# A mixer layer for prompt and samples: prompt's first section interleaved with the samples' last stages

### What is the reference?

```python
def mixer_layer(x, c, ...):            # x: prompt (8, 2048, 1024) and samples (128, 8, 1024)
    ada_shift, ada_scale, ada_gate = jnp.split(jax.nn.silu(c) @ w_ada + b_ada, 3, axis=-1)
    h = rmsnorm(x, g_norm) * (1.0 + ada_scale[:, None]) + ada_shift[:, None]
    p = h @ w_in
    p_shift, z_a, qk_pre, v_b, o_b, i_b, f_b, z_b, gl_a, gl_b = split_cols(p, IN_SIZES)
    ps = p_shift + mu_shift * (prev - p_shift)            # prev: the token before
    r, k, v, wl, al = split_cols(ps, SHIFT_SIZES)
    y_a, S_T = rwkv7_mix(r, k, v, wl, al, S0, ...)
    out_a = y_a * jax.nn.silu(z_a)
    ...                                                   # conv, gates
    hb, C_T, n_T, m_T = mlstm_chunkwise(q, k, v, i_pre, logf, C0, n0, m0)
    out_b = jax.nn.sigmoid(o_b) * head_rmsnorm(hb, gn_w) * jax.nn.silu(z_b)
    merged = jax.nn.sigmoid(gl_a) * (out_a @ w_up_a) + jax.nn.sigmoid(gl_b) * (out_b @ w_up_b)
    return x + ada_gate[:, None] * (merged @ w_out), states
# then y = rmsnorm(x, g_final), for prompt and samples; the states are outputs too
```

### What was edited?

- The memory of prompt is placed in two parts. `se` lies over tiles of the samples that are no longer used when the tail begins, and is free at a first mark, `Pfree`; `late` lies over those that the tail still uses, and is free at `Pbegin`.
- The samples' tail is cut into stages of its own and uses prompt's PSUM rings (`QA`, `QV`, slots of 512 columns). The list `ENTRY` interleaves them with prompt's norm, four heads, wl and two rkv projections of the first section.
- DVE sets `Pfree` after 5 memsets. The other memsets are done by GpSimd, which waits for the samples' y and states to have landed and sets `Pbegin`.
- The DMA queue waits for `Pfree`, loads prompt's first rows, then two of the samples' pieces, three of prompt's weights, the samples' last pieces, and a fourth weight. `xp`, the later weights and all else follow `Pbegin`.

```diff
     sb = Place(k.nc, SB_BASE)
     memory_both(k, sb)
-    memory_samples(k, Place(k.nc, sb.at))
-    memory_prompt(k, Place(k.nc, sb.at))
+    late = Place(k.nc, sb.at)
+    early = memory_samples(k, Place(k.nc, sb.at))
+    memory_prompt(k, late, Place(k.nc, early), early)
+    assert late.at <= early
     memory_psum(k)
 
...
+    early = sb.at
...
+def memory_prompt(k, late, se, top):
+    def sb(name, shape, dt=F32):
+        n = (2 if dt == BF16 else 4) * int(np.prod(shape[1:])) + 31
+        return (late if late.at + n <= top else se)(name, shape, dt)
+
     two = lambda n, s, dt=F32: [sb(f"{n}{i}", s, dt) for i in range(2)]
-    k.wr = [sb(f"wr{i}", (128, 2, 8, 128), BF16) for i in range(NW)]
-    k.wg = sb("wg", (128, 8, 16), BF16)
+    k.wr = [se(f"wr{i}", (128, 2, 8, 128), BF16) for i in range(NW)]
+    k.wg = se("wg", (128, 8, 16), BF16)
+    k.xh, k.xp, k.junk = [se(f"xh{i}", (128, D)) for i in range(2)], two("xp", (128, D)), [se(f"junk{i}", (128, D), BF16) for i in range(2)]
+    k.hTp = [(se if i == 0 else sb)(f"hTp{i}", (128, 8, 256), BF16) for i in range(3)]
...
+def pe_S_tg(k, gi, half):
+
+    pe, QA, hT = k.pe, k.QA, k.hTs[0]
+    if (gi, half) == (0, 0):
+        pe.wait_ge(k.RA.free, k.RA.nf)
+        pe.wait_ge(k.RV.free, k.RV.nf)
     wp = pe_piece(k, 37 + 2 * gi + 12 * half, 43 + 2 * gi + 12 * half)[:].rearrange("p (b k n) -> p b k n", k=8, n=128)
-    pb = RA.fill(pe, "gate", 0, gi, half)
+    pb = QA.fill(pe, "gate", 0, gi, half)
     for kk in range(8):
         i = mm(pe, pb[:, :], hT[:, kk, :], wp[:, :, kk, :], start=kk == 0, stop=kk == 7)
-    i.then_inc(RA.full, 1)
-    pe_piece_end(k, RA)
-
-
-def pe_tail(k):
-    pe, m, RA, RV, hT = k.pe, k.m, k.RA, k.RV, k.hTs[0]
-    for half in range(2):
-        pe.wait_ge(*(m.at("OB", 3) if half else m.at("OA", "z", 3)))
-        pb = RA.fill(pe, "oT", 0, half)
-        for k4 in range(4):
-            i = mm(pe, pb[:, k4 * 128:(k4 + 1) * 128], (k.OA if half == 0 else k.OB)[:, k4 * 128:(k4 + 1) * 128], k.ident[:])
-        i.then_inc(RA.full, 1)
-    for half in range(2):
-        pe_S_tg(k, half, 1)
-    pe.wait_ge(*RA.emptied("oT", 0, 1))
-    for half in range(2):
-        wp = pe_piece(k, 41 + 12 * half, 47 + 12 * half)[:].rearrange("p (b k n) -> p b k n", k=8, n=128)
-        for gi in range(2):
-            pb = RV.fill(pe, "up", 0, gi, half)[:, 0, :]
-            for kk in range(4):
-                i = mm(pe, pb[:, :], k.oT[:, gi * 4 + kk, :], wp[:, :, gi * 4 + kk, :], start=kk == 0, stop=kk == 3)
-            i.then_inc(RV.full, 1)
-        pe_piece_end(k, RV)
-    pe.wait_ge(*m.at("MG", 0))
-    for half in range(2):
-        pb = RA.fill(pe, "mgT", 0, half)
-        for k4 in range(4):
-            kk = half * 4 + k4
-            i = mm(pe, pb[:, k4 * 128:(k4 + 1) * 128], k.MGb[:, kk * 128:(kk + 1) * 128], k.identb[:])
-        i.then_inc(RA.full, 1)
-    pe.wait_ge(*RA.emptied("mgT", 0, 1))
-    for half in range(2):
-        wp = pe_piece(k, 61 + 4 * half, 63 + 4 * half)[:].rearrange("p (b k n) -> p b k n", k=8, n=128)
-        pb = RV.fill(pe)[:, 0, :]
-        for kk in range(8):
-            i = mm(pe, pb[:, :], k.mgT[:, kk, :], wp[:, :, kk, :], start=kk == 0, stop=kk == 7)
-        i.then_inc(RV.full, 1)
-        pe_piece_end(k, RV)
-
-
+    i.then_inc(QA.full, 1)
+    pe_piece_end(k, QA)
+
+
+def pe_S_oT(k, half):
+    pe, m, QA = k.pe, k.m, k.QA
+    pe.wait_ge(*(m.at("OB", 3) if half else m.at("OA", "z", 3)))
+    pb = QA.fill(pe, "oT", 0, half)
+    for k4 in range(4):
+        i = mm(pe, pb[:, k4 * 128:(k4 + 1) * 128], (k.OA if half == 0 else k.OB)[:, k4 * 128:(k4 + 1) * 128], k.ident[:])
+    i.then_inc(QA.full, 1)
+
+
+def pe_S_tu(k, half):
+    pe, QA, QV = k.pe, k.QA, k.QV
+    pe.wait_ge(*QA.emptied("oT", 0, 1))
+    wp = pe_piece(k, 41 + 12 * half, 47 + 12 * half)[:].rearrange("p (b k n) -> p b k n", k=8, n=128)
+    for gi in range(2):
+        pb = QV.fill(pe, "tu", 0, gi, half)
+        for kk in range(4):
+            i = mm(pe, pb[:, :], k.oT[:, gi * 4 + kk, :], wp[:, :, gi * 4 + kk, :], start=kk == 0, stop=kk == 3)
+        i.then_inc(QV.full, 1)
+    pe_piece_end(k, QV)
+
+
+def pe_S_tm4(k, half):
+    pe, m, QA = k.pe, k.m, k.QA
+    pe.wait_ge(*m.at("MG", half))
+    pb = QA.fill(pe, "mgT", 0, half)
+    for k4 in range(4):
+        kk = half * 4 + k4
+        i = mm(pe, pb[:, k4 * 128:(k4 + 1) * 128], k.MGb[:, kk * 128:(kk + 1) * 128], k.identb[:])
+    i.then_inc(QA.full, 1)
+
+
+def pe_S_to(k, half):
+    pe, QA, QV = k.pe, k.QA, k.QV
+    pe.wait_ge(*QA.emptied("mgT", 0, 1))
+    wp = pe_piece(k, 61 + 4 * half, 63 + 4 * half)[:].rearrange("p (b k n) -> p b k n", k=8, n=128)
+    pb = QV.fill(pe, "to", half)
+    for kk in range(8):
+        i = mm(pe, pb[:, :], k.mgT[:, kk, :], wp[:, :, kk, :], start=kk == 0, stop=kk == 7)
+    i.then_inc(QV.full, 1)
+    pe_piece_end(k, QV)
...
+def act_S_tg(k, gi, half):
+
+    act, m, A, QA = k.act, k.m, k.A, k.QA
+    if gi == 0:
+        act.wait_ge(*k.RV.filled("Ct0", 2, 8))
+        act.wait_ge(*m.at("Cd", 2))
+    else:
+        act.wait_ge(*m.at("sno", 3))
+    pb = QA.take(act)
+    act_f(act, (k.xo if gi else k.SGa)[:, half * 512:(half + 1) * 512], pb[:, :], AF.Sigmoid).then_inc(*A.frees(QA))
+
+
+def act_S_oT(k, half):
+    act, A, QA = k.act, k.A, k.QA
+    pb = QA.take(act)
+    act_f(act, k.oT[:, half * 4:half * 4 + 4, :].rearrange("p k t -> p (k t)"), pb[:, :], AF.Copy).then_inc(*A.frees(QA))
+
+
+def act_S_tm4(k, half):
+    act, A, QA = k.act, k.A, k.QA
+    pb = QA.take(act)
+    act_f(act, k.mgT[:, half * 4:half * 4 + 4, :].rearrange("p k t -> p (k t)"), pb[:, :], AF.Copy).then_inc(*A.frees(QA))
+
+
+def act_S_ty(k):
+    act, m, A, ssq = k.act, k.m, k.A, k.ssqs[0]
+    act.wait_ge(*m.at("xo", 0))
+    act_f(act, k.yt[:], k.xo[:], AF.Square, accum=ssq[:, 2:3]).then_inc(*A.put())
+    act.wait_ge(*A.last)
+    act_rstd(k, ssq[:, 3:4], ssq[:, 2:3], 1.0 / D, k.epsb[:, 0:1], "rsy", 0)
...
+def dve_S_tu(k, half):
+    v, V, QA, QV = k.dve, k.V, k.QA, k.QV
+    hs = slice(half * 512, (half + 1) * 512)
+    v.wait_ge(*QA.emptied("gate", 0, 1, half))
+    pb = QV.take(v)
+    tt(v, k.yt[:, hs], k.SGa[:, hs], pb[:, :], ALU.mult).then_inc(*V.frees(QV))
+    pb = QV.take(v)
+    tt(v, k.xo[:, hs], k.xo[:, hs], pb[:, :], ALU.mult).then_inc(*V.frees(QV))
+    v.wait_ge(*V.last)
+    tt(v, k.MGb[:, hs], k.xo[:, hs], k.yt[:, hs], ALU.add).then_inc(*V.put("MG", half))
+
+
+def dve_S_to(k, half):
+    v, V, QV = k.dve, k.V, k.QV
+    pb = QV.take(v)
+    hs = slice(half * 512, (half + 1) * 512)
+    v.wait_ge(*V.last)
+    tt(v, k.xo[:, hs], pb[:, :], k.gate_s[:, hs], ALU.mult).then_inc(*V.frees(QV))
+    v.wait_ge(*V.last)
+    tt(v, k.xo[:, hs], k.xo[:, hs], k.xt[0][:, hs], ALU.add).then_inc(*V.put(*(("xo", 0) if half else ())))
+
+
+def dve_S_ty(k):
+    v, m, V = k.dve, k.m, k.V
     v.wait_ge(*m.at("rsy", 0))
-    stt(v, k.yt[:], k.xo[:], ssq[:, 3:4], k.gfin_b, ALU.mult, ALU.mult).then_inc(*V.put("y", 0))
-
-
+    stt(v, k.yt[:], k.xo[:], k.ssqs[0][:, 3:4], k.gfin_b, ALU.mult, ALU.mult).then_inc(*V.put("y", 0))
...
+ENTRY = """
+tg:0:0 free oT:0 tg:0:1 oT:1 tg:1:0 tg:1:1 norm:0 tu:0 tu:1 tm4:0 head:0:0 tm4:1 head:0:1 head:0:2 head:0:3 to:0 to:1 wl:0 ty
+rkv:0:0:0 rkv:0:0:1 begin
+""".split()
...
+def dve_P_free(k):
+
+    v, m, V = k.dve, k.m, k.V
+    v.wait_ge(*V.last)
+    v.wait_ge(*m.at("cvo", 2))
+    v.wait_ge(*k.QA.emptied("gate", 0, 0, 0))
+    for t in (k.cy[0], k.ssqp):
+        v.memset(t[:], 0.0)
+    v.memset(k.epx[:, :, 0:1], 1.0)
+    v.memset(k.junk[0][:], 0.0)
+    v.memset(k.junk[1][:], 0.0).then_inc(*V.put("Pfree"))
+
+
+def pe_P_free(k):
+    k.pe.wait_ge(*k.m.at("Pfree"))
+
+
+def pe_P_begin(k):
+    k.pe.wait_ge(*k.m.at("Pbegin"))
+
+
+def act_P_free(k):
+    k.act.wait_ge(*k.m.at("Pfree"))
+
+
+def act_P_begin(k):
+    k.act.wait_ge(*k.m.at("Pbegin"))
+
+
+def pool_P_free(k):
+    k.gps.wait_ge(*k.m.at("Pfree"))
+
+
+def pool_P_begin(k):
+    g, m, G = k.gps, k.m, k.G
+    g.wait_ge(*m.at("yout", 0))
+    g.wait_ge(*m.at("stout", 0))
+    for t in (k.Hp[0], k.Hm, k.Cm, k.Cb, k.cq, k.g3):
+        g.memset(t[:], 0.0)
+    for p in range(2):
+        g.memset(k.vx[p][:, :, :, 64:65], 1.0)
+        g.memset(k.Mx[p][:], 0.0)
+        g.memset(k.Bnp[p][:], 0.0)
+    g.memset(k.zero8[:], 0.0)
+    g.memset(k.mhalf[:], 0.0).then_inc(*G.put("Pbegin"))
+
+
 def dve_P_begin(k):
-
-    v, m, V = k.dve, k.m, k.V
-    v.wait_ge(*V.last)
-    v.wait_ge(*m.at("yout", 0))
-    v.wait_ge(*m.at("stout", 0))
-    for t in (k.Hp[0], k.Hm, k.Cm, k.Cb, k.cy[0], k.cq, k.ssqp, k.g3):
-        v.memset(t[:], 0.0)
-    for p in range(2):
-        v.memset(k.vx[p][:, :, :, 64:65], 1.0)
-        v.memset(k.Mx[p][:], 0.0)
-        v.memset(k.Bnp[p][:], 0.0)
-    v.memset(k.epx[:, :, 0:1], 1.0)
-    v.memset(k.zero8[:], 0.0)
-    v.memset(k.junk[0][:], 0.0)
-    v.memset(k.junk[1][:], 0.0).then_inc(*V.put("Pbegin"))
...
+def sp_weights(k, j):
+    b0, n, _ = k.wuse[j]
```

(117 more changed lines are left out.)

24 lines of the change are left out of this document (5 added, 19 removed).

### What does the profiler show before the change?

How to read it: one execution, slowest core, us unless ns; L and a number is a source line. 1 busy time by engine, 2 the same in 40 slices (tenths; PEclk the granted TensorE clock), 3 DMA queues, 4 the chain that set the end, 5 groups by cost and what they waited for, 6 DMA issues and landing times.

```text
span 1292.5 us, 38862 instructions; the slowest of 8 cores (1267.4 to 1292.5 us)
## 1 busy us (share of the span) xinstructions
...
## 2 busy tenths in 40 slices
PE   7795355885781798899999999999989989998975
...
DVE  0010334553543689989999999999999999989864
ACT  1000102332222888888887887877977978857642
...
PEclk9976776675776898899999999999999999998988
DMA  8998962898653664356577577477567557647665
GB/s 226 218 227 153 122 186 37 100 134 143 165 163 126 202 192 146 116 166 213 157 252 237 148 241 227 146 255 222 163 220 245 179 168 260 193 131 235 175 195 173
DMA packets 134699, 234.50 MB, mean 181 GB/s; under 512 B 42954, under 2 KB 44235, under 8 KB 133964
## 3 DMA queue, kind: packets, MB, share of 16 engines
...
## 4 chain that ended last, share of the span: by engine, by line
PE 52%; DMA 16%; ACT 12%; DVE 12%; issue 5%; SPq 3%; POOL 1%; DVEq 0%; ACTq 0%; POOLq 0%
PE pv L171 35%; PE pa L171 16%; DMA sb_stg<-wblk 3%; DMA sb_wr<-wblk 3%; DMA sb_HsR<-S 3%; DMA sb_hTf<-conv 2%; DMA sb_wf<-w_ada 2%; ACT L157 1%; ACT sb_junk L157 1%; DMA wblk<-wblk_in 1%; SPq L1699 1%; DMA sb_Hs_in<-C 1%; ACT sb_NN L157 1%; ACT sb_pv L157 1%; ACT sb_Wp L157 1%
## 5 line engine op out<-in xcount | busy, mean ns | idle before, releaser
L171 PE MATMUL pv<-sb_hTp,sb_wr 128*128 128x256 bf16 x1984 | 239.6, 276 | 8.3 <-ACT sb_acc L157 3.5
L171 PEld LDWEIGHTS pv<-sb_hTp,sb_wr 128*128 128x128 bf16 x1984 | 192.0, 99 | 41.3 <-issue 6.8
L171 PE MATMUL pa<-sb_hTp,sb_wr 128*128 128x256 bf16 x1152 | 139.6, 276 | 5.0 <-ACT sb_Wp L157 1.4
L171 PEld LDWEIGHTS pa<-sb_hTp,sb_wr 128*128 128x128 bf16 x1152 | 109.9, 99 | 24.4 <-ACT sb_NN L157 2.5
L142 DVE SCALAR_TENSOR_TENSOR sb_acc<-sb_QKr,sb_pconv,sb_acc 128x256 f32<-128x256 f32 x192 | 104.7, 611 | 0.0
L171 PE MATMUL pv<-sb_sT,sb_wf 128*128 128x17 f32 x384 | 79.4, 366 | 7.7 <-DMA sb_wf<-w_ada 7.2
L171 PEld LDWEIGHTS pv<-sb_sT,sb_wf 128*128 128x128 f32 x384 | 79.2, 322 | 8.0 <-DMA sb_wf<-w_ada 7.4
L157 ACT ACT_TABLE_LOAD x60 | 77.0, 1283 | 2.5 <-PEq L3261 1.1
L157 ACT ACTIVATE sb_NN<-pa 128x512 bf16<-128x512 f32 (+1 forms) x110 | 58.6, 547 | 3.5 <-PE pa L171 3.5
L136 POOL TENSOR_TENSOR sb_Hm<-sb_Ht,sb_pLt 128x260 f32<-128x260 f32 x32 | 25.3, 791 | 209.1 <-DVE sb_Hp L136 209.1
L171 PE MATMUL pv<-sb_wr,sb_mg 128*128 128x256 bf16 x512 | 58.3, 273 | 1.6 <-DVE sb_mg L136 1.6
...
## 6 DMA issues: line engine op xcount, KB each, us to landing
...
```

Source lines behind the costliest of these rows:

```text
L171: return self.carry(self.h.matmul(out, **kw))
```

### What were the times without the change?

| what | value |
|---|---|
| median of 3 runs | 1293.38 us (1289.44 to 1294.27) |
| the profiled execution | 1293.53 us, its slowest core's span 1292.5 us |
| spans of the 8 cores | 1267.4 to 1292.5 us |
| busy in the span: TensorE, DVE, ScalarE, GpSimd | 83%, 71%, 58%, 17% |
| TensorE's granted clock, core 0, the slowest | 0.886 |
| DMA | 234.50 MB, mean 181 GB/s |

### What was predicted before the run?

The prediction took a chain through the samples' y and the memsets, not an engine, as the bound where the change acts. An 8 us lead less 1 to 2 us for late weights gave 1286.8 us, range 1279 to 1295.

### What happened to the run time?

About level: a run takes 0.34% less time than it did.

The changed kernel took 1289.21 us (median of 20 runs) against 1293.26 us before: ratio 0.9966, 95% interval [0.9951, 0.9981]. A second measurement gave 1288.88 against 1292.69 us, ratio 0.9967 [0.9951, 0.9983]. That is a gain of about 4 us. Ratios and intervals leave out the runs in which the cores of a die showed a lower granted clock and took longer.

A forecast was written before the change was run, and what follows sets the result against it.

The forecast's parts named there:

- y lands 12 us later: Samples' tail: y expected to land about 12 us later than before, at about 416.5 us instead of 404.6.
- the samples' weight pieces queued behind the first mark: DMA queue in the samples' tail: 2.25 MB of prompt's rows and weights delay the pieces, taking 8.7 us at 258 GB/s.
- The second reason: Samples' tail on ScalarE: prompt's norm, heads and wl, with table loads, run ahead of ty; no separate size given.
- GpSimd needs an estimated 5 us for the memsets: After y has landed: only GpSimd's memsets stand before prompt's third rkv projection, 5 us, ending at 421.5 us.
- A table load and the lora matmuls, 2 us, lie between the second mark and sg: Behind the memsets: a table load and the lora matmuls bring ScalarE from 421.5 to sg at about 423.5 us.
- The lead at sg is 8 us: Prompt's first sg on ScalarE: start at about 423.5 us instead of 431.7, counted as 8 us in the sum.
- One to two microseconds go back to weights issued after the second mark: Behind the second mark: prompt's weights four to six, issued only then, cost 1 to 2 us of the gain.
- The sum is 6 to 7 us: Whole kernel: 8 us less 1 to 2 us for late weights, a gain of 6 to 7 us.
- Behind it prompt runs as before: Prompt's sections after its entry: run as before, bound by TensorE, with no further change in time.

### Why was the prediction right, and where it was not?

The main cause of the gain of about 4 us (1289.21 us against 1293.26, ratio 0.9966 [0.9951, 0.9981]): norm, transposes and the first projections of prompt (`wl` and two of `rkv`) now run while the samples finish. So ScalarE's first eviction `sg` of prompt, among the first work behind the mark `Pbegin`, starts 9.5 us earlier, counted from the samples' first gate (50.0 instead of 59.5 us, median of the cores). With the early loads and both marks kept, but prompt's first stages put behind the samples' last ones, the kernel took 1298.14 us, more than before (ratio 1.0033 [1.0011, 1.0054]), and that eviction started at 60.3 us. At most 4.3 of these 10 us are GpSimd's memsets, which in that kernel stood behind prompt's second projection; at least 6 are the interleaving. On the slowest cores more than half of the lead is lost again within the next 20 us.

The prediction had the mechanism, the direction and the time within its range (1286.8 us, 1279 to 1295). The range held the time before as well, so being inside it says little. It forecast 6 to 7 us of gain and gave a gain of over 0.5% the highest chance (0.48); the measured one is 0.34%. Errors of its terms partly cancelled: the lead was larger than forecast and the loss behind the mark larger still. Point by point:

- *y lands 12 us later.* It was stored 12.4 us later (42.0 instead of 29.6). That is luck in part, as the given reasons were two and one was wrong. The first, the samples' weight pieces queued behind the first mark, prompt's rows and prompt's weights, is right. With the gate's piece issued ahead of the mark and prompt's weights behind all pieces, y was stored at 36.0 us, 6.0 earlier, and the kernel took 1282.72 us (ratio 0.9896). Of the 6.4 us that were left, 5.4 stand ahead of the first up projection, which starts as its piece lands (15.1 us, where it was 9.6). The step left out why: the new list puts the second gate's matmuls behind the mark `Pfree`, and their piece's buffer is the one that this piece needs. With TensorE freed from that mark, y came only 0.8 us earlier, since the DMA queue itself waits for the mark and issues prompt's rows ahead of the piece, which landed at 13.9 us. The second reason, ScalarE's work for prompt, costs at most 1.2 us: that much earlier y came with prompt's stages behind it. The Trainium skill says in "DMA: Bandwidth & Descriptors", section "Queues, rings and completion order", that each DMA engine consumes descriptors in ring order. By that rule the trace agrees: the wait for the second up projection's piece fell from 4.11 to 2.02 us on core 3 when prompt's weights were put behind it.
- *GpSimd needs an estimated 5 us for the memsets.* Its 14 memsets needed 3.0 us (417.04 to 420.07), 0.31 us for 260 columns. The estimate took the groups of two-input and cast instructions for the price of a memset. (The kernel before had 18 memsets on DVE, not 16.)
- *A table load and the lora matmuls, 2 us, lie between the second mark and sg.* They took 2.2 us. The Trainium skill gives 1283 ns for such a load in "ScalarE: Activation LUTs", section "What ACT_TABLE_LOAD costs"; the trace agrees, with 1.28 us. It adds about 1380 ns of drain to each switch, and there the measurement differs: behind a load at 408.19 us on core 3 the next activation starts at 409.49, 0.02 us after its end.
- *The lead at sg is 8 us.* It was 9.5; the difference is about that of the memsets, 2 us.
- *One to two microseconds go back to weights issued after the second mark.* This is the term that was too small. The prediction gave no row for it. TensorE waited 3.15 and 1.25 us for them on core 3, and its clock fell to 0.70 of full speed over the 20 us behind sg. On the three slow cores the lead at the second sg (that of prompt's next pair) was 4 us, against 7.7 in the median. With three of these weights issued ahead of the mark the kernel took 1286.29 us (ratio 0.9930 [0.9911, 0.9950]): the term is 3 us by the times and 4.7 by the ratios. The prediction had nothing of the clock. A core that waited 4.6 us but kept the clock at 0.97 lost only 1 us between the two sg, core 3 lost 5.
- *The sum is 6 to 7 us.* It took the chain of one core for that of all. The median core gained 5.7 us and the slowest 4.2 in the second measurement. The cores differ in their waits for transfers and in their clock, and the slowest sets the time.
- *Behind it prompt runs as before.* So it did: from the second sg to the end both kernels need 841 to 842 us.

What stays open is how much of the loss behind the mark is the wait itself and how much the lower clock behind it, as the run that took away the one took away the other. Open is also why the kernel with the pieces first gained 6.5 us in time over the changed one, where its traces show 3.4 to 5.5.
